# A mixture-of-experts layer on one core: all four row blocks of each expert weight as lead and rest

### Which function is being tuned?

```python
def moe(h, w_router, b_router, w_gate, b_gate, w_up, b_up, w_down, b_down):
    t = h.reshape(-1, d)                      # 1024 tokens, d = 1024
    top_val, top_idx = lax.top_k(t @ w_router + b_router, 4)     # 4 of 32 experts
    ...
    g = lax.ragged_dot(xs, w_gate, sizes) + b_gate[e_sorted]
    u = lax.ragged_dot(xs, w_up, sizes) + b_up[e_sorted]
    g = jnp.minimum(g, 7.0)
    u = jnp.clip(u, -7.0, 7.0)
    a = (u + 1.0) * (g * jax.nn.sigmoid(1.702 * g))
    ys = lax.ragged_dot(a, w_down, sizes) + b_down[e_sorted]
    ...                                       # weighted sum of each token's four rows
```

### What was edited?

All four row blocks of every weight half are made as lead and rest; the four-byte block at the start of a unit goes. In each half TensorE multiplies four times lead by lead, four times lead by rest, and then four times rest by lead, where it took the three kinds in turn for each row block. It waits for the lead, for the rest, and for the rest of the rows (`split_done`) one by one. To fit, `x2f` and `a2f` share their room, `a_rows` holds one half, `y_rows2` lies in `g_sb` (so `gated` waits for `y_out` first), and the lists of items are shorter.

```diff
-        SPLIT, SLOTS = KH - 1, 4
-        SN = SPLIT * HALF
+        SLOTS = 4
+        SN = KH * HALF
...
-        x2f, a2f = (sb(n, [P, KC, NT2]) for n in ("x2f", "a2f"))
-        a_rows = sb("a_rows", [P, 2, HALF])
+        x2f = sb("x2f", [P, KC, NT2])
+        a2f = x2f
+        a_rows = sb("a_rows", [P, HALF])
...
-        y_rows, y_rows2 = sb("y_rows", [P, D]), sb("y_rows2", [P, QW])
+        y_rows, y_rows2 = sb("y_rows", [P, D]), g_sb[:, 0:QW]
...
-                nc.scalar.copy(lead[h % SLOTS], raw(u, t, slice(0, SPLIT))).then_inc(lead_done, 1)
+                nc.scalar.copy(lead[h % SLOTS], raw(u, t, slice(0, KH))).then_inc(lead_done, 1)
...
-                nc.scalar.copy(al[:, h], psb[2 * h][:, 0:SPLIT * P].rearrange("p (k n) -> p k n", n=P))
-                nc.scalar.copy(af[:, h, :], psb[2 * h][:, SPLIT * P:KH * P]).then_inc(af_done, 1)
+                nc.scalar.copy(al[:, h], psb[2 * h][:, :].rearrange("p (k n) -> p k n", n=P)).then_inc(al_done, 1)
...
-                v.tensor_tensor(rest[h % SLOTS], raw(u, t, slice(0, SPLIT)), lead[h % SLOTS].bitcast(F32), ALU.subtract).then_inc(rest_done, 1)
+                v.tensor_tensor(rest[h % SLOTS], raw(u, t, slice(0, KH)), lead[h % SLOTS].bitcast(F32), ALU.subtract).then_inc(rest_done, 1)
...
                 if h == 0 and not first:
+                    dve.wait_ge(y_out, 32 * w)
                     dve.wait_ge(at2_ready, w)
...
-                if not first:
-                    dve.wait_ge(at_ready, n - 1)
-                v.scalar_tensor_tensor(a_rows[:, h, :], u_sb, 1.0, g_sb, ALU.add, ALU.mult).then_inc(a_done, 1)
+                if h or not first:
+                    dve.wait_ge(at_ready, n)
+                v.scalar_tensor_tensor(a_rows[:, :], u_sb, 1.0, g_sb, ALU.add, ALU.mult).then_inc(a_done, 1)
...
-            def unit(w, u, whole, l, r_, first_k, to, split_done, n, before=False):
+            def unit(w, u, l, r_, first_k, to, split_done, n, before=False):
-                for t in range(2):
-                    pe.wait_ge(w_in[u][t], 16 * (w + 1))
-                for t in range(2):
-                    last = mm(to[t], whole, raw(u, t, slice(SPLIT, KH)).rearrange("p k n -> p (k n)"), start=first_k, stop=False)
-                    if before and t == 0:
-                        last.then_inc(unit_free, 1)
-                pe.wait_ge(split_done, n)
                 for t in range(2):
                     h = 2 * u + t
+                    pe.wait_ge(lead_done, 12 * w + h + 1)
+                    for k in range(KH):
+                        last = mm(to[t], l[:, k, :], lead[h % SLOTS][:, k, :], start=first_k and k == 0, stop=False)
+                        if before and t == 0 and k == 0:
+                            last.then_inc(unit_free, 1)
                     pe.wait_ge(rest_done, 12 * w + h + 1)
-                    for k in range(SPLIT):
-                        mm(to[t], l[:, k, :], lead[h % SLOTS][:, k, :], start=False, stop=False)
-                        mm(to[t], r_[:, k, :], lead[h % SLOTS][:, k, :], start=False, stop=False)
-                        last = mm(to[t], l[:, k, :], rest[h % SLOTS][:, k, :], start=False, stop=False)
+                    for k in range(KH):
+                        mm(to[t], l[:, k, :], rest[h % SLOTS][:, k, :], start=False, stop=False)
+                    if t == 0:
+                        pe.wait_ge(split_done, n)
+                    for k in range(KH):
+                        last = mm(to[t], r_[:, k, :], lead[h % SLOTS][:, k, :], start=False, stop=False)
                     last.then_inc(half_free, 1)
...
-                pe.wait_ge(xf_done, 2 * w + 2)
-                pe.wait_ge(xr_done, 2 * w + 1)
+                pe.wait_ge(xl_done, 2 * w + 2)
```

More of the change, by code:

```diff
@@ L1305, in experts @@
         w_d = sb("w_d", [P, KC, D])
-        with nc.sbuf_tensor("d_leads", [P, SLOTS, SPLIT, HALF], F32R) as leads:
+        with nc.sbuf_tensor("d_leads", [P, SLOTS, KH, HALF], F32R) as leads:
             pass
-        space = sb("space", [P, 6, D])
-        rests_own = sb("rests", [P, 2, SPLIT, HALF], F32R)
+        space = sb("space", [P, 8, D])
+        rests_own = sb("rests", [P, 2, KH, HALF], F32R)
         rest_view = rest_y.rearrange("p a b -> p (a b)")[:, 0:2 * SN].rearrange("p (s k n) -> p s k n", s=2, n=HALF)
@@ L1313, in experts @@
         x_rows, x_rows2 = sb("x_rows", [P, D]), sb("x_rows2", [NT2, D])
-        (xl, xr), xf = (sb(n, [P, 2, SPLIT, P], F32R) for n in ("xl", "xr")), sb("xf", [P, 2, P])
-        (al, ar), af = (sb(n, [P, 2, SPLIT, P], F32R) for n in ("al", "ar")), sb("af", [P, 2, P])
-        x2f, a2f = (sb(n, [P, KC, NT2]) for n in ("x2f", "a2f"))
-        a_rows = sb("a_rows", [P, 2, HALF])
+        xl, xr = (sb(n, [P, 2, KH, P], F32R) for n in ("xl", "xr"))
+        al, ar = (sb(n, [P, 2, KH, P], F32R) for n in ("al", "ar"))
+        x2f = sb("x2f", [P, KC, NT2])
+        a2f = x2f
+        a_rows = sb("a_rows", [P, HALF])
         gsu = sb("gsu", [P, 3, HALF])
         g_sb, s_sb, u_sb = (gsu[:, n, :] for n in range(3))
-        y_rows, y_rows2 = sb("y_rows", [P, D]), sb("y_rows2", [P, QW])
+        y_rows, y_rows2 = sb("y_rows", [P, D]), g_sb[:, 0:QW]
         bias_gu, bias_d = sb("bias_gu", [P, D], F32R), sb("bias_d", [P, D], F32R)
@@ L1326, in experts @@
         at2, at2_u = sb("at2", [P, 1]), sb("at2_u", [P, 1], U32)
-        ids_sb, e_all, e_f = sb("ids_sb", [1, P], I32), sb("e_all", [P, 1], I32), sb("e_f", [P, 1])
+        ids_sb, e_all, e_f = sb("ids_sb", [1, ITEMS + 2], I32), sb("e_all", [P, 1], I32), sb("e_f", [P, 1])
         PK = PLE // P
@@ L1331, in experts @@
         bias_raw = space[:, 2 * PK:2 * PK + 2, :]
-        pT = a_rows[:, :, 0:PLE].rearrange("p s (k n) -> p s k n", n=P)
+        pT = a_rows[:, :].rearrange("p (s k n) -> p s k n", s=2, n=P)
         ple_out = (y_rows[:, :], gsu[:, 0:2, :].rearrange("p a n -> p (a n)"))
@@ L1358, in experts @@
             sem(n) for n in ("gu_ready", "g_done", "gu_read", "s_done", "over_done", "a_done", "limits_set"))
-        at_ready, af_done, ar_done, xt_ready, xf_done, xr_done = (
-            sem(n) for n in ("at_ready", "af_done", "ar_done", "xt_ready", "xf_done", "xr_done"))
+        at_ready, al_done, ar_done, xt_ready, xl_done, xr_done = (
+            sem(n) for n in ("at_ready", "al_done", "ar_done", "xt_ready", "xl_done", "xr_done"))
         y_ready, y_done = sem("y_ready"), sem("y_done")
@@ L1426, in _ @@
             sp.wait_ge(item_out, 16)
-            sp.dma_start(ids_sb[:, :], S["items"][0:1, :]).then_inc(item_back, 16)
-            sp.dma_start(class_sb[:, :], S["items"][1:2, :]).then_inc(item_back, 16)
+            sp.dma_start(ids_sb[:, :], S["items"][0:1, 0:ITEMS + 2]).then_inc(item_back, 16)
+            sp.dma_start(class_sb[:, :], S["items"][1:2, 0:ITEMS + 2]).then_inc(item_back, 16)
             sp.wait_ge(item_back, 32)
@@ L1485, in _ @@
             nc.gpsimd.memset(x_rows2[:, :], 0.0).then_inc(rows_clear, 1)
-            nc.gpsimd.memset(y_rows2[:, :], 0.0).then_inc(rows_clear, 1)
-            pool.wait_ge(rows_clear, 3)
+            pool.wait_ge(rows_clear, 2)
             pool.wait_ge(slots_done, 1)
@@ L1515, in turned_rows @@
                     act.wait_ge(xt_ready, 2 * w + n + 1)
-                    nc.scalar.copy(xl[:, n], psb[2 * n + 1][:, 0:SPLIT * P].rearrange("p (k n) -> p k n", n=P))
-                    nc.scalar.copy(xf[:, n, :], psb[2 * n + 1][:, SPLIT * P:KH * P]).then_inc(xf_done, 1)
+                    nc.scalar.copy(xl[:, n], psb[2 * n + 1][:, :].rearrange("p (k n) -> p k n", n=P)).then_inc(xl_done, 1)
             def sigmoid(w, first, h):
@@ L1639, in make_rest @@
                 dve.wait_ge(lead_done, 12 * w + h + 1)
-                v.tensor_tensor(rest[h % SLOTS], raw(u, t, slice(0, SPLIT)), lead[h % SLOTS].bitcast(F32), ALU.subtract).then_inc(rest_done, 1)
+                v.tensor_tensor(rest[h % SLOTS], raw(u, t, slice(0, KH)), lead[h % SLOTS].bitcast(F32), ALU.subtract).then_inc(rest_done, 1)
             def rest_rows(w):
                 for n in range(2):
-                    dve.wait_ge(xf_done, 2 * w + n + 1)
-                    v.tensor_tensor(xr[:, n], psb[2 * n + 1][:, 0:SPLIT * P].rearrange("p (k n) -> p k n", n=P), xl[:, n].bitcast(F32),
+                    dve.wait_ge(xl_done, 2 * w + n + 1)
+                    v.tensor_tensor(xr[:, n], psb[2 * n + 1][:, :].rearrange("p (k n) -> p k n", n=P), xl[:, n].bitcast(F32),
                                     ALU.subtract).then_inc(xr_done, 1)
             def rest_a(w, h):
-                dve.wait_ge(af_done, 2 * w + h + 1)
-                v.tensor_tensor(ar[:, h], psb[2 * h][:, 0:SPLIT * P].rearrange("p (k n) -> p k n", n=P), al[:, h].bitcast(F32),
+                dve.wait_ge(al_done, 2 * w + h + 1)
+                v.tensor_tensor(ar[:, h], psb[2 * h][:, :].rearrange("p (k n) -> p k n", n=P), al[:, h].bitcast(F32),
                                 ALU.subtract).then_inc(ar_done, 1)
@@ L1842, in turn_a @@
```

(14 more changed lines are left out.)

### Where does the old version spend its time?

One profiled execution on the slowest core, in us unless ns is written; L12 is line 12 of the kernel. 1 busy time (PEld: TensorE's weight loads), 2 busy tenths in 40 slices (PEclk: granted clock), 3 DMA queues, 4 the chain that ended last, 5 costly groups with the idle time before them and its releaser, 6 DMA issues. The chain is left out here.

```text
span 2905.4 us, 37934 instructions
## 1 busy us (share of the span) xinstructions
PE 2686.6 (92%) x12424; PEld 1744.2 (60%) x12425; DVE 1923.8 (66%) x3265; ACT 1150.9 (40%) x1501; POOL 474.6 (16%) x503
## 2 busy tenths in 40 slices
PE   1977999999999899669999999999999999999968
PEld 1564644444467548436677666667666666776756
DVE  3863579999757845636677666657666665776636
ACT  3201331111133321135555555546555554665522
POOL 0001015210000030141122121121221212221210
PEclk9957999999999899789999999999999999999989
DMA  3253000111110063388889798969797788998832
GB/s 99 44 78 109 30 29 29 41 57 58 38 39 1 3 199 109 105 290 296 302 306 364 276 350 304 322 235 377 266 367 284 274 285 284 369 360 303 289 121 94
DMA packets 277363, 565.57 MB, mean 195 GB/s; under 512 B 48962, under 2 KB 64836, under 8 KB 277284
## 3 DMA queue, kind: packets, MB, share of 16 engines
q1 hardware_dynamic: 239908, 515.50, 50.0%
q0 software_dynamic: 23760, 41.54, 6.1%
q10 hardware_dynamic: 13616, 7.50, 1.1%
HBM read 518.51 MB, written 52.12 MB: 196 GB/s over the span
## 5 line engine op out<-in xcount | busy, mean ns | idle before, releaser
L1511 ACT CAST d_leads<-ring 128x1536 fp32r<-128x1536 f32 x272 | 401.8, 1478 | 308.1 <-PE banks L1864 308.1
L1862 PE MATMUL banks<-d_leads,d_xl 128*128 128x512 f32 x816 | 375.7, 460 | 0.0
L1640 DVE TENSOR_TENSOR d_rests<-ring,d_leads 128x1536 fp32r<-128x1536 f32 x136 | 238.6, 1755 | 173.6 <-ACT d_leads L1511 173.6
L1640 DVE TENSOR_TENSOR rest_y<-ring,d_leads 128x1536 fp32r<-128x1536 f32 x136 | 238.9, 1757 | 140.7 <-ACT d_leads L1511 136.7
L1863 PE MATMUL banks<-d_leads,d_xr 128*128 128x512 f32 x816 | 318.3, 390 | 0.0
L1854 PE MATMUL banks<-ring,d_xf 128*128 128x512 f32 x544 | 263.9, 608 | 3.6 <-issue 3.6
L1511 ACT CAST d_leads<-d_w_d 128x1536 fp32r<-128x1536 f32 x136 | 201.3, 1480 | 101.5 <-PE banks L1864 101.5
L923 PE MATMUL banks<-hT,b_wring 128*128 128x512 f32 x512 | 222.3, 592 | 0.0
L1479 POOL DMA_INDIRECT s_r<-d_y_rows,d_cur x34 | 55.5, 1634 | 990.0 <-ACT d_y_rows L1538 530.0
L1863 PEld LDWEIGHTS banks<-d_leads,d_xr 128*128 128x128 f32 x816 | 153.9, 189 | 61.4 <-issue 32.8
L1862 PEld LDWEIGHTS banks<-d_leads,d_xl 128*128 128x128 f32 x816 | 153.8, 188 | 60.9 <-issue 24.5
(11 more groups left out here) (414 smaller groups left out, 4830.3 us busy)
## 6 DMA issues: line engine op xcount, KB each, us to landing
ring<-w_gate SPq DMA_DIRECT2D x136, 1024.0 KB, 8.7
ring<-w_up SPq DMA_DIRECT2D x136, 1024.0 KB, 10.6
d_w_d<-w_down SPq DMA_DIRECT2D x136, 1024.0 KB, 8.3
b_wring<-w_in SPq DMA_DIRECT2D x7, 2048.0 KB, 8.0
a_x_all<-x SPq DMA_DIRECT2D x8, 512.0 KB, 11.3
s_mix_s<-b_buf SPq DMA_DIRECT2D x16, 256.0 KB, 2.0
s_gate_a<-b_buf SPq DMA_DIRECT2D x16, 256.0 KB, 2.0
c_gate<-s_gate_a SPq DMA_DIRECT2D x16, 256.0 KB, 2.8
```

The source lines that it names most:

```text
L1511: nc.scalar.copy(lead[h % SLOTS], raw(u, t, slice(0, SPLIT))).then_inc(lead_done, 1)
L1640: v.tensor_tensor(rest[h % SLOTS], raw(u, t, slice(0, SPLIT)), lead[h % SLOTS].bitcast(F32), ALU.subtract).then_inc(rest_done, 1)
L1862: mm(to[t], l[:, k, :], lead[h % SLOTS][:, k, :], start=False, stop=False)
```

### How fast was the old version?

| | us |
|---|---|
| median of 3 runs | 2906.9 (2906.38 to 2909.08) |
| the profiled execution: time, span | 2907.36, 2905.4 |
| TensorE matmul busy | 2686.6 (92%) |
| weight load busy | 1744.2 (60%) |
| VectorE busy | 1923.8 (66%) |
| ScalarE busy | 1150.9 (40%) |
| make_lead from the ring, L1511, x272 | 401.8 busy |
| make_rest from the ring, L1640, x136 (into rest_y) | 238.9 busy |
| the four-byte block from the ring, L1854, x544 records | 263.9 busy |

### What happened to the run time?

Run time went down by 0.63%.

| | before | after |
|---|---|---|
| median | 2906.64 us (4 runs, 2903.61 to 2909.08) | 2887.86 us (4 runs, 2886.94 to 2890.29) |
| ratio, 95% interval | | 0.9937 (0.992 to 0.9954) |
| span of the profiled execution | 2905.4 us | 2884.9 us |
| TensorE matmul busy | 2686.6 us | 2619.0 us |
| VectorE busy | 1923.8 us | 2145.1 us |

The kernel is 18.8 us faster, a quarter of the 74 us forecast, and outside the range of 2812 to 2862 us. TensorE has 67.6 us less to do in the whole span, but it no longer works without a pause: of 1300 us in the middle of the items it is idle in 40.6 us, where it was idle in none.

A forecast was written before the change was run, and what follows sets the result against it. TensorE was taken as the bound: 90 us saved there, less light items' losses, left 32 us from heavy and 42 from light items, 74 in all, so 2906.9 - 74 = 2833 us, range 2812 to 2862.

The forecast's parts named there:

- TensorE bounds, and its saving: In each unit, six products replace the four-byte block: 0.44 us less a unit, 2.64 an item, 90 us over 204 units.
- Heavy items keep their whole gain: The twelve heavy items were to keep all 2.64 us each, 32 us together.
- Light items lose tenths for VectorE and up to 1 us for the scatter: TensorE's waits in the 22 light items were to leave about 1.9 us gain each, 42 us together.
- slower case: Light items' first gates wait 3 us or more for the scatter, items last 41 us, not 39: about 2920 us; chance 0.04.
- VectorE nearly full: In light items VectorE's work was to rise from 27 to 29 us to about 34 to 35 of 37, plus sigmoid waits.
- DMA has room: DMA, at a share of 1.05 around the change, was to have room, as heavy items leave it idle.
- the 16 us of losses taken off: Light items' waits for VectorE and the scatter, taking the 90 us saving on TensorE down to 74 us.

The follow-up runs named there:

- the first experiment: The changed kernel with only VectorE's order altered: the rest of the second gated half made ahead of the next item's first weight rest; 2866.25 us, ratio 0.9863.

### Why the forecast missed: two waits, and the place in a queue

The time fell by 18.8 us (2906.64 to 2887.86, ratio 0.9937, interval 0.992 to 0.9954), where 74 were forecast. The main cause is that TensorE, which had no idle time within the items, now stands in each of them for `d_ar`, the rest of the second gated half: 32.6 us over 30 items, 1.1 us each, and 7.9 us more for its lead `d_al` in the 11 heavy items (those with more than 128 tokens) among them. Two things make it late. VectorE makes a rest of the next item's weight first (2.29 us, in the kernel before 1.76), and in light items it has also waited for the residual's scatter before the first gate. With `d_ar` and `d_al` made ahead of the next item's first weight, and the scatter of `y_rows2` issued first with its own semaphore, the changed kernel takes 2833.83 us. So these two held back 54 us of some 73.

Point by point:

- **TensorE bounds, and its saving.** The forecast took 0.44 us a unit, 90 us in all, from the steps in one heavy item. The mechanism was right, the size was too large. Items in which TensorE never stands went from 38.25 to 35.97 us and from 49.35 to 47.06 us: 2.28 us an item, 0.38 a unit, 34 x 2.28 = 78 us. Part of the difference can be read. Between light items' units the four-byte block takes 1.71 us (1573.88 - 0.23 - 1571.94) and not 1.82; a product was put at 0.230 us where it is 0.227 in the long run; and the first four products behind work in four bytes take 1.03 us (1572.58 to 1573.61) and not 0.91, which the changed kernel pays too. In the FP8 and Floating Point Precision page of the Trainium skill, section TensorE Precision Notes, true FP32 is four passes through the array. With a product of the short format, 0.227 us, taken as one pass, a four-byte product would by that rule cost 4 x 0.227 = 0.91 us, an estimate, and the block of two 1.82; the trace has 1.71 and 1.82.
- **Heavy items keep their whole gain.** This step failed outright: they gained 0.4 us where 2.64 were forecast, 27 us over the twelve. The argument was that VectorE has slack in a heavy item, and over the item it has. But its queue is in order: in one heavy item `d_al` was ready at 1931.99 and VectorE was in a weight rest until 1934.2, so that TensorE stood 0.78 us for `d_ar`, behind 0.71 us for `d_al`, which ScalarE had made behind a lengthened lead of 1.90 us (1.47 before). With only VectorE's order changed heavy items gained 1.5 us (47.83 us), with ScalarE's too all 2.29 (47.06 us). In the kernel before, the same two moves changed nothing (0.9998, 0.9988 to 1.0008): there `d_ar` was ready 0.78 us ahead of the first product behind TensorE's wait in a light item, and 0.13 us ahead in a heavy one.
- **Light items lose tenths for VectorE and up to 1 us for the scatter.** This allowance was too small: light items gained 13 us over all 22, where 42 were forecast, 29 us of the miss. Both waits came, and they are one chain, the one that the forecast held for its slower case of 3 us or more a gate: the first gate waited for the scatter in 20 of the 30 items, 27.7 us, 1.4 us each, and VectorE was then too late with `d_ar`. The scatter that the gate waits for landed 9.4 us after its issue at the median, where 8.1 were read before, and its issue alone took 2.8 or 3.6 us in 18 of the 30 items, where it had taken 1.57. Most light items gained 0.2 to 0.7 us, those behind a heavy one 0.5 to 1.2. Two lost, 0.5 and 1.9 us; in the latter TensorE's stand of 1.79 us was followed by eight products at a granted clock of 0.50. With the scatter alone issued early the kernel took 2861.2 us, 26.7 less.
- **VectorE nearly full.** It was busy in 36 to 37 of 40 us in light stretches, about as forecast. That alone costs little: with both moves and the early scatter it is busier still (1104 of 1300 us), and TensorE is idle in 1.0 us of them.
- **DMA has room.** Right: at 328 GB/s and a share of 0.92 in the kernel of 2833.83 us, TensorE waits for no weight there.
- **The order of the products** was left out of the sum. It matters much: with the old order over four row blocks, and the waits for the rests at the start of a unit that belong to it, the kernel took 3023.82 us.

That the kernel with the moves and the early scatter takes the 2833 us of the forecast is luck and does not bear the forecast out: the saving on TensorE was put 12 us too high, at 90 us for 78, and the 16 us of losses taken off are some 5 us in that kernel.

The two causes could not be seen one at a time. With `d_ar` moved alone the kernel took 2866.25 us, and the wait for the scatter grew from 27.7 to 48.8 us; with `d_al` moved as well, 2868.7 us.

What stays open: how the 83 us that the old order of products cost in light items split between TensorE's waits and the lower clock, and why the issue of a scatter, begun at the same place among VectorE's rests, sometimes takes 3.3 and sometimes 5.5 us.

### What carries over to other kernels?

When a long operation of an in-order engine grows, look at what stands behind it in the queue and is asked for sooner, not at the engine's share; put results that the bounding engine wants next ahead of what is made for later. Read in the trace before how long each result is ready ahead of the wait for it, also where nobody waits: 0.13 us was all that a heavy item had. Work on the bounding engine that needs none of the others' results is the cover under which the others come late. Here the four-byte block was such cover, and the eight products that replaced it; with neither, in the old order of products, the kernel took 3023.82 us. Test suspected waits together as well as singly, since one that is taken away may pass its time to the next.

### What did the runs show of the hardware?

- **VectorE's two-input operations hold up GpSimd's indirect DMA.** The issue of the first scatter took 1.62 to 1.64 us in all 30 items of the kernel before, where no weight rest ran when it began. In the kernel with both moves and the early scatter it took 1.62 to 1.65 us eleven times, again with no rest running at its start, 3.27 to 3.30 nine times and 5.47 to 5.51 eleven times. All twenty long ones began 0.5 us into a rest of 2.28 us. The nine ended 1.49 to 1.52 us behind the end of that rest, the eleven as long behind the end of the next one; the 5.72 us of the first experiment, too, end 1.50 us behind a rest. A rest that begins 0.3 us after an issue does not lengthen it: the second scatter of the kernel before took 1.55 to 1.58 us 29 times of 30, over such rests or none. The thirtieth began under a rest, took 2.03 us and ended 1.45 us behind it. One of the nine:

```profile
1540.70 2.28 DVE L1640 TENSOR_TENSOR rest_y<-ring,d_leads 128x2048 fp32r<-128x2048 f32 x1
1541.20 3.27 POOL L1481 DMA_INDIRECT s_r<-d_gsu,d_at_u  x1 [14.99 <-ACT d_y_rows L1538]
1542.90 2.28 DVE L1640 TENSOR_TENSOR d_rests<-ring,d_leads 128x2048 fp32r<-128x2048 f32 x1
```

  The SBUF — State Buffer page of the Trainium skill, section "SBUF: two separate sides", says that VectorE with two SBUF inputs and a GpSimd operation that reads SBUF lock one port pair for a whole instruction, and the other is blocked. By that rule an issue that begins under a rest would wait for its end, and the rows above agree; that VectorE is held up in turn they do not show, as the rest that begins under the issue keeps its 2.28 us. No run here changed VectorE's operations at that place alone, so the cause is supported, not isolated.
- **A gap in TensorE can cost more than its length.** Behind a gap of 3.32 us twelve products stepped by 0.438 us, behind one of 3.80 us seven by 0.43, and behind one of 1.79 us in the changed kernel eight by 0.43, against 0.227 in the undisturbed stream: a granted clock of 0.50 and of 1.00. A gap of 1.25 us in a light item of the changed kernel had no such tail. Over 1400 to 2700 us the granted clock was 1.00 in the changed kernel and 0.95 with the old order of products.
